# A two-block transformer kernel: seven block products per pair in the second up-projection, and the first memory attention inside the convolution tiles

### What does this kernel compute?

```python
# first block, 1024 tokens
bg, cg, u = jnp.split(conv_in, 3, axis=-1)                    # 3 x 384 channels of the projection
y_conv = (bg * causal_dwconv(cg * u, conv_w_short[l])) @ w_conv_out[l]
mem_kv = (rms_norm(mem, g_mem[l]) @ w_mem_kv[l]).reshape(b, m, 2, N_CROSS_HEADS, HEAD_DIM)
y_mem = memory_attention(qc, mem_kv[:, :, 0], mem_kv[:, :, 1]) @ w_mem_out[l]   # 4 heads of 64, 256 memory tokens
# memory_attention:
logits = jnp.einsum('bshd,bmhd->bhsm', qc, km) * HEAD_DIM ** -0.5
p = jax.nn.softmax(logits, axis=-1)
return jnp.einsum('bhsm,bmhd->bshd', p, vm)

# second block, its last part
x = layer_norm(DN_ALPHA * x + y, ln_mix_g[layer], ln_mix_b[layer])
h = jnp.square(jax.nn.relu(x @ w_up[layer]))                  # 1024 -> 4096
x = layer_norm(DN_ALPHA * x + h @ w_down[layer], ln_ffn_g[layer], ln_ffn_b[layer])
```

### What does the change do?

In groups 1 to 7 of the second feed-forward, two up-projection tiles at a time are treated as a 2 x 2 matrix of weight quadrants (output block x half of the inputs), and the tokens as a 2 x 2 matrix (half of the inputs x half of the tokens). Their product is formed from seven block products of 4 blocks x 3 matmuls each, where it was eight. VectorE forms four sums of token quadrants once, behind group 0, and ScalarE and VectorE split them in high and low parts. GpSimd forms four sums of weight quadrants for each pair; ScalarE rounds the seven pieces, GpSimd takes their low parts. Partial results meet in four PSUM banks: ScalarE copies four of them for each pair, VectorE adds three times. Group 0 stays as it was.

The first memory attention is cut in steps of one query block, and these are placed between parts of the nine convolution tiles on TensorE. On VectorE and ScalarE its steps are interleaved with single operations of the top-k rounds (84 operations in all, as before) and the convolution's steps. The splitting of the keys and queries of the sparse attention moves behind the convolution tiles.

```diff
...
+            def weight_pieces(i, c):
+                t, pair = T_FF2 + 2 * c, c - 2
+                first, second = slice(0, 512), slice(512, 1024)
+                w11, w12, w21, w22 = (raw[:, (t + n) % RAW, half] for n in range(2) for half in (first, second))
+                for n in range(2):
+                    pool.wait_ge(weights_loaded[(t + n) % RAW], i * (16 * FF2_TILES // 2) + (16 * ((t + n) // 2) + 16))
+                if c == 0:
+                    pool.wait_ge(parts["hidden2"][1], i * FG)
+                pool.tensor_tensor(w_sum, w21, w22, ALU.add).then_inc(w_combined, 1)
+                pool.wait_ge(piece_rounded, i * 10 + (5 * pair + 1))
+                lower(0, w11).then_inc(piece_split, 1)
+                pool.drain()
+                pool.tensor_tensor(w21, w11, w21, ALU.subtract).then_inc(w_combined, 1)
+                pool.drain()
+                pool.tensor_tensor(w11, w_sum, w11, ALU.subtract).then_inc(w_combined, 1)
+                pool.wait_ge(piece_rounded, i * 10 + (5 * pair + 2))
+                lower(1, w12).then_inc(piece_split, 1)
+                pool.drain()
+                pool.tensor_tensor(w12, w12, w11, ALU.subtract).then_inc(w_combined, 1)
+                for q, src in ((2, w11), (3, w_sum), (4, w21)):
+                    pool.wait_ge(piece_rounded, i * 10 + (5 * pair + q + 1))
+                    lower(q, src).then_inc(piece_split, 1)
+                pool.drain()
+                for n, (q, src) in enumerate(((5, w12), (6, w22))):
+                    pool.wait_ge(weights_rounded, i * FF2_TILES + (t + n + 1))
+                    lower(q, src).then_inc(weights_split, 1)
+
+            def weight_group(i):
+                for c in range(2):
+                    weight_pieces(i, c)
+                t = T_FF2 + FG
...
-            memory(T_MEM, qc_f, 0)
-
-
-            for t in range(T_CONV, T_GATE):
-                tile(t, t)
...
+            def memory_logits(n):
+
+                pe.wait_ge(lg_exp, n) if n else pe.wait_ge(sums_free[1], (T_CONV - 1) // 2 + 1)
+                for h in range(4):
+                    o, r = 512 * (h % 2) + MEM * (h // 2), slice(HD * (h % 2), HD * (h % 2) + HD)
+                    last = pe.matmul(side[:, 0, o:o + MEM], qc_f[r, h // 2, n * P:n * P + P], km_f[r, h // 2, :],
+                                     start=h < 2, stop=True, skip_group_check=True)
+                last.then_inc(lg_ready, 1)
+
...
+            for c in range(CONV_TILES):
+                t = T_CONV + c
+                pe.wait_ge(sums_free[t % 2], t // 2)
+                pe.wait_ge(weights_split, t + 1)
+                product(t % 2, halves(dense, t % 2), a_hi, a_lo, 3, end=False)
+                if c:
+                    memory_turn(c - 1)
+                product(t % 2, halves(dense, t % 2), a_hi, a_lo, 6, begin=3, end=False)
+                if c:
+                    memory_values(c - 1)
+                else:
+                    emptied(pe, T_MEM + 2)
+                    emptied(pe, T_MEM + 3)
+                    for mt in range(2):
+                        for j in range(2):
+                            last = pe.transpose(side[:, 1, mt * MEM + j * P:mt * MEM + j * P + P],
+                                                vm_t[:, j, mt * P:mt * P + P], ident[:, :])
+                    last.then_inc(mturned, 1)
+                if c < TB:
+                    memory_logits(c)
+                product(t % 2, halves(dense, t % 2), a_hi, a_lo, KB, begin=6).then_inc(tile_done, 1)
 
...
-            repeat(pe, FF2_GROUPS - 1, feed(
-                T_FF2, U_FF2, FG, parts["hidden2"][1], FG, (FF2_TILES, FF2_USES),
-                lambda: first_two(T_FF2, U_FF2, parts["x3"][1], lambda: moments(3, 1, U_OUT2), lambda: spread(3, 1), 5, 9), 0))
-            feed(T_FF2, U_FF2, FG, parts["hidden2"][1], FG, (FF2_TILES, FF2_USES), None, 0, True)(FF2_GROUPS - 1)
...
+            def moving(q, b):
+
+                first, second = slice(0, 512), slice(512, 1024)
+                return ((a_hi[:, b, first], a_lo[:, b, first]), (a_hi[:, 4 + b, first], a_lo[:, 4 + b, first]),
+                        (t2_hi[:, b, :], t2_lo[:, b, :]), (t1_hi[:, b, :], t1_lo[:, b, :]), (t3_hi[:, b, :], t3_low(b)),
+                        (a_hi[:, 4 + b, second], a_lo[:, 4 + b, second]), (a_hi[:, b, second], a_lo[:, b, second]))[q]
+
+            def seven_products(i, c):
+                t, pair = T_FF2 + 2 * c, c - 2
+                own, first_out, cross = quad_bank(3 * c), quad_bank(1), quad_bank(2)
+                for q, (o, start) in enumerate(((own, True), (first_out, True), (own, False), (cross, True), (own, False),
+                                                (cross, False), (own, False))):
+                    if q < 5:
+                        pe.wait_ge(piece_split, i * 11 + (5 * c + q + 1 - 11))
+                    else:
+                        pe.wait_ge(weights_split, i * FF2_TILES + (t + q - 4))
+                    if q == 0:
...
+                    s, half = piece_place(q)
+                    for b in range(4):
+                        w = slice(half.start + P * b, half.start + P * b + P)
+                        hi, lo = moving(q, b)
+                        pe.matmul(o, w_hi[:, s, w], hi, start=start and b == 0, stop=False, skip_group_check=True)
+                        pe.matmul(o, w_hi[:, s, w], lo, start=False, stop=False, skip_group_check=True)
+                        last = pe.matmul(o, w_lo[:, s, w], hi, start=False, stop=b == 3, skip_group_check=True)
+                    if q < 6:
+                        last.then_inc(piece_done, 1)
+                    else:
+                        last.then_inc(tile_done, 2)
...
+            def feed_sevenths(i, tiles):
+                if isinstance(i, int) and i == 1:
+                    pe.wait_ge(comb_split, 2 * KB + 4)
+                for c in range(2):
+                    seven_products(i, c)
...
+            def round_piece(i, c, q):
+
+                t, pair = T_FF2 + 2 * c, c - 2
+                first, second = slice(0, 512), slice(512, 1024)
+                r0, r1 = t % RAW, (t + 1) % RAW
+                src = (raw[:, r0, first], raw[:, r0, second], raw[:, r0, first], w_sum, raw[:, r1, first], raw[:, r0, second],
+                       raw[:, r1, second])[q]
...
+                s, half = piece_place(q)
+                act.activation(w_hi[:, s, half], src, ACT.Copy).then_inc(piece_rounded if q < 5 else weights_rounded, 1)
...
+            def copy_part(i, c, n):
+
+                t, pair = T_FF2 + 2 * c, c - 2
+                if n < 3:
+                    act.wait_ge(piece_done, i * 12 + (6 * pair + (1, 3, 4)[n]))
+                    if n == 0:
+                        since(act, quad_taken, i, 6, 3 * pair)
+                    act.activation((first_copy, second_copy, third_copy)[n], quad_bank(2 if n == 2 else 3 * c), ACT.Copy
+                                   ).then_inc(part_copied, 1)
...
-            memory(0, 0)
-            for k in range(2):
-                low((ym_hi[:, k, :], ym_lo[:, k, :]), k, ym_f[:, k, :], "ym", k + 1)
-            meet(dve, "dve", met_n)
...
+            for n in range(topk_before(0)):
+                topk_op(n)
+            dve.wait_ge(mturned, 1)
+            dve.tensor_copy(vm_f[:, :, :], side[:, 1, 0:512].rearrange("p (m d) -> p m d", m=2))
+            for c in range(CONV_TILES):
+                j = c // 3
+                if c < TB:
+                    memory_max(c)
+                if c:
+                    memory_low(c - 1)
+                first = topk_before(c)
+                for n in range(first, first + 2):
+                    topk_op(n)
+                if c < TB:
+                    memory_normalise(c)
+                if c % 3 == 0 and c:
+                    low((yc_hi[:, j - 1, :], yc_lo[:, j - 1, :]), j - 1, T[:, 2, :], "yc", j)
+                if c % 3 == 1:
+                    conv_products(j)
+                if c % 3 == 2:
+                    conv_outputs(j)
+                for n in range(first + 2, topk_before(c + 1)):
+                    topk_op(n)
+            low((yc_hi[:, 2, :], yc_lo[:, 2, :]), 2, T[:, 2, :], "yc", 3)
+            dve.drain()
...
+            def token_sum(n):
+
+                if n == 0:
+                    last = dve.tensor_tensor(t1[:, :, :], quads[1], quads[0], ALU.subtract)
+                elif n == 1:
+                    dve.drain()
+                    last = dve.tensor_tensor(t2[:, :, :], quads[3], t1[:, :, :], ALU.subtract)
+                elif n == 2:
+                    dve.tensor_tensor(t3[:, :, :], quads[3][:, 0:3, :], quads[1][:, 0:3, :], ALU.subtract)
+                    last = dve.tensor_tensor(t3_end[:, :], quads[3][:, 3, :], quads[1][:, 3, :], ALU.subtract)
+                else:
+                    dve.drain()
+                    last = dve.tensor_tensor(t4[:, :, 512:S], quads[2], t2[:, :, :], ALU.subtract)
+                last.then_inc(comb_ready, 1)
+
```

(208 more changed lines are left out.)

152 lines of the change are left out of this document (133 added, 19 removed).

### What does the profiler show before the change?

How to read it: one execution, slowest core, us unless ns; L and a number is a source line. 1 busy time by engine, 2 the same in 40 slices (tenths; PEclk the granted TensorE clock), 3 DMA queues, 4 the chain that set the end, 5 groups by cost and what they waited for, 6 DMA issues and landing times.

```text
span 3044.2 us, 34739 instructions
## 1 busy us (share of the span) xinstructions
PE 2870.5 (94%) x13006; PEld 2326.4 (76%) x13006; DVE 1702.7 (56%) x2300; ACT 794.2 (26%) x1447; POOL 1180.6 (39%) x653
## 2 busy tenths in 40 slices
PE   7978999999998999999999799999798999999997
PEld 4767788886776888888887677888675888888885
DVE  3876999988545323333234558888756322333327
ACT  3444011107413110101112446666513000000003
POOL 2431344441242333333334335555542333333331
PEclk9979999999999999999999999999898999999998
DMA  3210112221321111111111200000111111111111
GB/s 144 59 35 15 49 69 78 83 83 49 128 94 35 49 49 49 48 48 48 48 48 49 111 15 28 22 29 23 68 43 34 49 49 48 48 48 48 48 49 62
DMA packets 44730, 165.71 MB, mean 54 GB/s; under 512 B 5000, under 2 KB 5640, under 8 KB 43600
## 3 DMA queue, kind: packets, MB, share of 16 engines
q1 hardware_dynamic: 36448, 128.85, 12.6%
q10 hardware_dynamic: 8176, 35.43, 3.1%
HBM read 146.66 MB, written 16.78 MB: 54 GB/s over the span
## 4 chain that ended last, share of the span: by engine, by line
PE 82%; DVE 11%; ACT 2%; issue 2%; POOL 1%; DVEq 1%; DMA 0%; ACTq 0%; SPq 0%; POOLq 0%
PE dense L568 21%; PE dense L569 21%; PE dense L572 21%; PE dense L959 2%; PE dense L960 2%; PE dense L961 2%; DVE stay L2070 2%; DVE a_lo L1647 2%; PE dense L608 1%; PE dense L609 1%; PE dense L610 1%; PE dense L861 1%; PE side L997 1%; ACT T L1207 1%; DVE score L1736 1%
## 5 line engine op out<-in xcount | busy, mean ns | idle before, releaser
L472 POOL TENSOR_TENSOR w_hi<-raw,zero 128x1024 fp32r<-128x1024 f32 x210 | 403.7, 1922 | 1524.0 <-PE dense L572 1257.8
L568 PE MATMUL dense<-a_hi,w_hi 128*128 128x512 f32 x2000 | 783.1, 392 | 17.2 <-DVE T L1801 5.6
L569 PE MATMUL dense<-a_lo,w_hi 128*128 128x512 f32 x2000 | 781.6, 391 | 0.0
L572 PE MATMUL dense<-a_hi,w_lo 128*128 128x512 f32 x2000 | 618.6, 391 | 0.0
L474 POOL TENSOR_TENSOR w_lo<-raw,w_hi 128x1024 fp32r<-128x1024 f32 x210 | 528.9, 2519 | 16.5
L568 PEld LDWEIGHTS dense<-a_hi,w_hi 128*128 128x128 f32 x2000 | 377.4, 189 | 98.5 <-issue 8.2
L572 PEld LDWEIGHTS dense<-a_hi,w_lo 128*128 128x128 f32 x2000 | 377.3, 189 | 78.8
L569 PEld LDWEIGHTS dense<-a_lo,w_hi 128*128 128x128 f32 x2000 | 377.5, 189 | 78.2
L568 PE MATMUL dense<-b_hi,w_hi 128*128 128x512 f32 x832 | 327.2, 393 | 5.2 <-DVE T L1976 2.5
L569 PE MATMUL dense<-b_lo,w_hi 128*128 128x512 f32 x832 | 324.7, 390 | 0.0
L1956 DVE TENSOR_TENSOR x_res<-x_res,dense 128x1024 f32<-128x1024 f32 x100 | 122.1, 1221 | 329.5 <-PE dense L572 328.2
(11 more groups left out here) (260 smaller groups left out, 4319.7 us busy)
## 6 DMA issues: line engine op xcount, KB each, us to landing
raw<-in_w_stream SPq DMA_DIRECT2D x231, 512.0 KB, 3.2
x_in<-in_x_t SPq DMA_DIRECT2D x8, 512.0 KB, 7.7
spill_gate<-T ACTq DMA_DIRECT2D x8, 512.0 KB, 2.6
spill_part<-gates ACTq DMA_DIRECT2D x8, 512.0 KB, 2.6
back<-spill_gate ACTq DMA_DIRECT2D x8, 512.0 KB, 3.7
back<-spill_part ACTq DMA_DIRECT2D x8, 512.0 KB, 4.6
x_res<-in_x_t ACTq DMA_DIRECT2D x2, 2048.0 KB, 8.6
spill_x<-x_res ACTq DMA_DIRECT2D x1, 4096.0 KB, 13.6
```

The lines of the kernel that those rows point to most:

```text
L472: pool.tensor_tensor(w_hi[:, r % 2, :], raw[:, r, :], zero[:, 0:1].broadcast_to([P, D]), ALU.add).then_inc(weights_rounded, 1)
L568: pe.matmul(o, w_hi[:, slot, w], hi[:, k, x], start=b == 0, stop=False)
L569: pe.matmul(o, w_hi[:, slot, w], lo[:, k, x], start=False, stop=False)
L572: last = pe.matmul(o, w_lo[:, slot, w], hi[:, k, x], start=False, stop=stop)
```

### How long did it take before?

| | |
|---|---|
| median of 3 runs | 3042.81 us |
| the profiled execution | 3046.05 us, span 3044.2 us |
| TensorE matmuls | 2870.5 us busy (94%), 13006 instructions |
| VectorE | 1702.7 us busy (56%) |
| GpSimd | 1180.6 us busy (39%) |
| ScalarE | 794.2 us busy (26%) |
| chain that ended last | TensorE 82%, VectorE 11%, ScalarE 2% |
| mean granted TensorE clock | 0.973 |

### What was expected?

TensorE alone was taken to set the second feed-forward's time, with VectorE nearly as tight in the memory attention and convolution. 3042.8 - 35 - 18 = 2990 us, range 2976 to 3008 us.

### Faster or slower?

The kernel needs nearly the same time, 0.3% less.

| | before | after |
|---|---|---|
| median | 3043.08 us (14 runs) | 3034.86 us (14 runs) |
| profiled execution, span | 3046.05 us, 3044.2 us | 3034.26 us, 3032.5 us |
| TensorE matmuls | 2870.5 us busy, 13006 | 2846.9 us busy, 12838 |
| VectorE busy | 1702.7 us | 1777.0 us |
| GpSimd busy | 1180.6 us | 1301.6 us |

The change makes the kernel 0.3% faster: the ratio is 0.997, with a 95% interval from 0.9963 to 0.9976. That is 8 us, where 53 us were forecast. The 168 matmuls are gone, as counted.

The account below looks back on a forecast made before the run.

Parts of the forecast that it names:

- Step 1: Second feed-forward: 168 matmuls go in seven groups, 38.1 us; with 3 us allowed for new waits, 35 us gained.
- Step 2: Memory attention and convolution tiles: eight query blocks dealt into nine tiles take 144 us instead of 162, 18 us gained.
- The rival to the forecast: Second feed-forward: loading and combining weights doesn't fit behind products; 14 pairs wait about 6 us each; 3071 us; slower 0.03.

### Why the prediction missed

**The forecast was 2990 us (2976 to 3008), 53 us faster; 8 us came.** The direction was right, both sizes were far off, and the range didn't hold the time. The main cause is that the helpers, not TensorE, then set the pace: VectorE up to the gates (a first gate product 4.8 us earlier where TensorE was 22 us earlier), and the row GpSimd, VectorE, ScalarE in the second feed-forward, where TensorE waits at the change of pairs and before the down-projection (4 of the 5.4 us per group were lost). They are late because the change hands work to VectorE and GpSimd at the same time, where they slow each other. That they set the pace is shown by runs that took work from them; that the slowing accounts for the lateness is read from the traces, and no run removed it alone.

**Step 1: 35 us from 168 matmuls fewer.** The count was right (13006 to 12838), and 24 matmuls per group are 5.4 us. But a group fell only from 87.35 to 86.0 us. Of the 4 us that are missing, 2.9 us are idle time of TensorE, nearly all of it the waits before the third product of the second pair (1.8 us) and before the down-projection (0.9 us). The other 1.1 us are in longer busy time: the group's 362 matmuls took 83.06 us, where 362 took 81.97 us before. Two of the seven groups lost another 1.6 us each to a lower granted clock (0.79 in the 8 us around the wait). The step that failed was "I allow 3 us for small new waits". It set GpSimd's half-tile operation at 1.26 us and took VectorE's idle time as free. Beside each other GpSimd's operations took up to 2.1 to 2.3 us, VectorE's squares 2.3 us and its low parts 2.4 us, against 1.3, 1.4 and 1.2 us alone. An estimate from these rows: the two squares and the low part ahead of ScalarE's copy were stretched by 3.0 us, more than the wait of 1.8 us, and the low part ahead of the down-projection by 1.7 us (2.96 against 1.22), more than the wait of 0.9 us. GpSimd's operations ahead of its low part for the third product were stretched by 2.5 us, more than the 1.4 us that TensorE waited for it with ScalarE's copy moved ahead. The kernel before already gave a sign of it, low parts of 1.85 to 1.94 us in this stage, which the forecast left out. With GpSimd's weight sums cut to one column a group took 84.9 us. With ScalarE's copy moved ahead alone it took 85.5 us, since the wait only passed to GpSimd; with both it took 83.4 us, and the kernel 3011.8 us, 24 us less than the full change.

**Step 2: 18 us from the memory attention inside the convolution tiles.** TensorE's side came out 4 us better than forecast: it reached the first use of the memory output 22 us earlier. VectorE didn't follow. Its first gate product came only 4.8 us earlier (411.5 against 416.2 us), so TensorE waited 9.8 us in the first two gate blocks and ran at a granted clock of 0.92 to 0.96 between 390 and 480 us. Its busy time in the stage rose by 4 us for the same number of matmuls, and 8 us were left at the end of the gates. The step that failed was to carry VectorE's busy time of the two stretches over unchanged (121 us, "nearly as tight as TensorE"), and then to give no term to the remark that it "may enter the gate stage some microseconds later" and "has little slack there". In the stretch up to the last convolution step it rose from 124.8 to 148.2 us, more than the 144 us that the whole stretch was to take. The normalisation grew by 15.5 us and the keys' low parts by 3.6 us; the operations that took longer are those that overlapped GpSimd, which stood still during the memory attention before and now splits weights at the same time. Another 4.3 us come from the memory output's low parts, now made in 16 small steps instead of 2; smaller changes cancel. With one top-k round of 11 us left out of the gate stage, the first gate product came 8.8 us earlier, the first wait went, the second stayed at 3.9 us, and the kernel took 3017.2 us, 20 us less than the full change: VectorE holds this stage.

Of the 8 us at the end of the gates, 4 were left at 1028 us, at the start of the next dense stage. The stretch between them took 344 us against 340 before, its matmuls 325.8 against 321.7 us, at a mean granted clock of 0.97 against 0.98. As far as the traces tell that isn't the change's doing: with the second feed-forward alone changed, which leaves everything up to there as it was, this stretch took 343 us too, at 0.97.

**The slowing itself** is a matter of which operands are read. VectorE's operations on two SBUF operands (low parts of keys and hidden tiles, the new squaring) and the normalisation in SBUF are stretched when GpSimd is at work. Its `max` over the scores, the maximum over PSUM (1.22 us in all eight blocks, before and after) and the sums with one operand in PSUM (0.69 us) aren't. The Trainium skill, in the page "SBUF — State Buffer", section "Who interferes with whom", has a rule that fits: a VectorE instruction with two SBUF inputs contends with a GpSimd instruction that reads SBUF, and one in a two-port mode, such as `tensor_scalar` can enter, contends with GpSimd too, where whoever issues first has the shared ports for its whole instruction. This case's trace agrees: four normalisations of 0.35 us each took 3.39 us while one GpSimd operation of 2.39 us ran. By that rule VectorE's 121 us couldn't have been kept.

**The rival to the forecast**, that loading and combining the weights doesn't fit behind the products, named one of the engines that held the second feed-forward; it was set at 6 us of waits per pair where 4 us per group were lost in all, and the loading was not the limit: with GpSimd's sums shortened and the copy ahead no wait was left in front of a piece.

**What stays open:** no run kept VectorE and GpSimd apart with all else unchanged, neither in the memory attention nor in the feed-forward (the squaring from PSUM, as before, would be one way), so how much of the loss is the slowing and how much the added work is an estimate. The low part before the down-projection (0.9 us of wait in each group) was not tried. Why the clock fell in only two groups, though all had much the same wait, isn't known. It fell with waits of 1.8 to 2.0 us in the trace of the full change and in two others, and in none of three with other waits.

### What carries over to other kernels?

When work is moved next to other work, price each helper's operations as they run beside their new neighbours: an engine that stood still during the old stage can lengthen another's operations on SBUF operands. Where TensorE's work shrinks in a stretch, add up the helpers' work to the next hand-over first: here VectorE's first gate product moved by 4.8 us where TensorE's work had moved by 22 us; and once a wait appears, look what stands just behind it before expecting its whole length back.

### What did the runs show of the hardware?

- GpSimd and VectorE slowed each other both ways: 1.38 to 2.3 us for VectorE's square of 128 x 1024 (3.4 us once in each group), 1.22 to 2.4 us for its low part (3.0 us once in each group), 1.3 to 2.3 us for GpSimd's 128 x 512 operations.
- A wait of 6.5 us and one of 3.3 us in a dense stage went along with a granted clock of 0.92 (412 to 440 us) and 0.96 (440 to 480 us). The same 1228 matmuls took 4 us more there than before, beside the 9.8 us of waits:

```profile
412.00:440.00 28.00, 27.27 (x112) 22.44 (x113) 27.61 (x45) 3.96 (x6) 7.57 (x4) 0.92 0.20 74
440.00:480.00 40.00, 36.70 (x155) 29.92 (x154) 39.29 (x70) 2.84 (x5) 13.88 (x7) 0.96 0.23 79
```
